# Two one-pass products with ones in place of one fp32 product, for the squares of eight attention heads

## The chip, the cores and the metric

The kernel runs on one core of a Trainium2 chip. The metric is the device time of one execution in microseconds (us). Before the change three runs took 1630.22, 1630.38 and 1631.73 us, so the median is 1630.38 us.

The engines are named as the profile names them: PE is TensorE, with PEld its weight loads; DVE is VectorE; ACT is ScalarE; POOL is GpSimd; SP is the engine that issues the DMA loads of the weights.

## What is computed

Two transformer-like blocks run one after the other on 512 tokens of width 1024 in fp32. The change lies in the first block's gated attention (the HGRN2 branch). It has 8 heads of width 128. The output `o` of each head is normalised by the root of its mean square over the head's 128 channels, and then gated:

```python
def rmsnorm(x, g):
    xf = x.astype(jnp.float32)
    y = xf * lax.rsqrt(jnp.mean(xf * xf, axis=-1, keepdims=True) + EPS)
    return (y * g.astype(jnp.float32)).astype(x.dtype)

# in hgrn2_branch, o is (tokens, heads, 128):
o = hgrn2_chunkwise(q, k, v, log_f)
o = rmsnorm(o, norm_g) * jax.nn.silu(zo)
```

## The kernel before

All activations lie transposed, channels on the 128 partitions and the 512 tokens along a row. So the mean over a head's channels is a sum over partitions. PE forms it: a 128x128 matrix of ones times the squares gives the sum of the squares, on every partition at once.

Large matrix products are made from halves. A weight panel `raw` (128x1024) is loaded by SP's DMA. ACT rounds it to an upper half `w_hi` of type fp32r (`upper`, L1538), and POOL subtracts that from `raw` to give the lower half `w_lo` (`panel_lower` and `lower`, L830). PE then makes three one-pass fp32r products, w_hi by h_hi (L897), w_hi by h_lo (L898) and w_lo by h_hi (L905). A dense product (`dense`, `products`) of one panel is 24 such matmuls of 128x512. Products between fp32 operands, as in the attention itself, take several passes; the trace shows each as two weight loads and two matmuls.

The order of work is written out by hand for every engine, with semaphores between them. For the attention, PE runs a loop over the first six heads i, then two heads written out. One turn is: `head_levels(i)` (scores by levels, L1014 to L1055), two dense products that project head i+1 (`head_in`), `head_values(i)` (the head's output in PSUM bank 6, L1064 and L1069), a dense product that projects head i+2, `head_sum(i)` (the product with ones, L1076), and one more dense product. In the written-out part head 6 has other dense products around its sum, and head 7 has `up(0, 2)` ahead of it.

Beside this, ACT and DVE prepare the next head. DVE runs `head_prepare(i + 1)`: from cumulated log gates it forms, for nine jobs j in turn (JOBS is 1, 2, 4, 8, "k", 16, 32, 64, "q"), an exponent (`exponent`, L2293 and L2294, or L2287), which ACT turns into a decay (`head_decays`, L1638), and which DVE then multiplies on to keys and queries (`weigh`, L2318 and L2319, or L2306 and L2310). ACT squares the output of head i in the middle of this, ahead of job 32 (`head_square`, L1665), into the tile `sq`. Its semaphore `hsq_made` is what `head_sum` waits for. After the sum, ACT takes the inverse root into the tile `rstd` (`head_root`: a table load, Ln at L1669, a table load, Exp at L1671), and DVE applies it in `head_on` (L2384, L2388).

The sum itself is one fp32 matmul:

```python
pe.wait_ge(hsq_made, i + 1)
pe.matmul(bank[7][:], ones[:], hsq, start=True, stop=True).then_inc(hss_done, 1)
```

Of the kernel before, what the change touches and what calls it, by code (L numbers as in the profile page):

```python
# [17 lines left out]
F32 = mybir.dt.float32  # L18
F32R = mybir.dt.float32r
U8 = mybir.dt.uint8  # L20
ALU = mybir.AluOpType
ACT = mybir.ActivationFunctionType

P = 128
S = 512
# [15 lines left out]
HH = 8  # L41
# [4 lines left out]
JOBS = [1, 2, 4, 8, "k", 16, 32, 64, "q"]  # L46
# [180 lines left out]
class Steps:  # L227
# [5 lines left out]
    def link(self, ins):  # L233
        self.n = self.n + 1
        ins.then_inc(self.sem, 1)
        self.eng.wait_ge(self.sem, self.n)
# [27 lines left out]
def two_blocks(nc, A, out, stop=None):  # L264
    ctx = ExitStack()
    with ctx:
        def sem(name):
            return ctx.enter_context(nc.semaphore(name))


        place = [(nc.sbuf_base + ROW // 2 - 1) // ROW * ROW + ROW // 2]

        def sb(name, shape, dt, at=None):
            size = 1
            for n in shape[1:]:
                size *= n
            size = (size * (1 if dt == U8 else 4) + 63) // 64 * 64
            if at is None:
                at = place[0]
                place[0] += size  # L280
            else:
                at, place_end = at[0], at
                place_end[0] += size
            return nc.alloc_sbuf_tensor_at(name, shape, dt, offset=at)
# [9 lines left out]
        ones = sb("ones", [P, P], F32)  # L294
# [4 lines left out]
        keep_at = place[0]  # L299
        keep = sb("keep", [P, S], F32)  # L300
        cap = sb("cap", [P, P], F32)
        sq = sb("sq", [P, 2, S], F32)
        rstd = sb("rstd", [P, S], F32)
        hf = sb("hf", [P, 2, S], F32)
# [7 lines left out]
        def area(offset):  # L312
            return [base + offset]
# [3 lines left out]
        a = area(0)  # L317
# [5 lines left out]
        a = area(H_AT)  # L323
# [14 lines left out]
        qk = sb("qk", [P, NMASK - 2, S], F32, a)  # L338

        vf, on = hf[:, 1, :], hf[:, 0, :]  # L340
        zo, hsq = sq[:, 1, :], sq[:, 0, :]
        hrs = rstd[:]
        end_h = a[0]

        a = area(16 * K)
# [14 lines left out]
        a = area(87 * K)  # L360
        wsT = sb("wsT", [P, GG, P], F32, a)
        end_g = a[0]
        a = area(H_AT)
# [6 lines left out]
        a = area(0)  # L370
# [8 lines left out]
        a = area(0)  # L379
# [44 lines left out]
        a = area(MQ_AT)  # L424
# [9 lines left out]
        a = area(0)  # L434
# [30 lines left out]
        a = area(0)  # L465
# [6 lines left out]
        bank = [ctx.enter_context(nc.psum_tensor(f"bank{b}", [P, S], F32)) for b in range(8)]  # L472
# [47 lines left out]
        kv_done = sem("kv_done")  # L520
        av_done = sem("av_done")
        hsq_made = sem("hsq_made")
        hss_done = sem("hss_done")
        hrs_made = sem("hrs_made")
        on_made = sem("on_made")
# [103 lines left out]
        def aux_released(eng, b, n, i=0, per=0):  # L629
            if not isinstance(i, int) or n + i * per > 0:  # L630
                eng.wait_ge(aux_free[b], n + i * per)
# [242 lines left out]
        def _(pe):  # L874
# [91 lines left out]
            for k in range(DT):  # L966
                mm = pe.matmul(bank[0][:], w_lo[:, 0, k * P:(k + 1) * P], h_hi[:, k, :], start=False,
                               stop=(k == DT - 1))
# [25 lines left out]
            for g in range(GG):  # L994
                aux_released(pe, 4 + g, AUX_G[4 + g] + 1)
                for n in range(NT):
                    if g == 0:
                        pe.wait_ge(vn_made, n + 1)
                    mm = pe.matmul(bank[4 + g][:, n * P:(n + 1) * P], vn[:, n, g * P:(g + 1) * P], wsT[:, g, :],
                                   start=True, stop=True, skip_group_check=True)  # L1000
# [71 lines left out]

            def head_sum(i):
                aux_released(pe, 7, AUX_H[7] + 2, i, H_AUX[7])
                pe.wait_ge(hsq_made, i + 1)
                pe.matmul(bank[7][:], ones[:], hsq, start=True, stop=True).then_inc(hss_done, 1)  # L1076

            def up(i, n):
                if n % 4 == 1:
# [447 lines left out]
        def _(act):  # L1527
# [134 lines left out]

            def head_square(i):
                act.wait_ge(av_done, i + 1)
                act.activation(hsq, bank[6][:], ACT.Square).then_inc(hsq_made, 1)  # L1665

            def head_root(i):
                act.wait_ge(hss_done, i + 1)
# [483 lines left out]
        def _(dve):  # L2152
# [111 lines left out]
            def chunks(ap):  # L2264
                return ap.rearrange("p (c s) -> p c s", s=CHUNK)

            def head_prepare(i):
                dve.wait_ge(soft_made, i + 1)
                if not isinstance(i, int) or i > 0:
                    dve.wait_ge(level_done, i * NMASK)  # L2270
                zf = bank[H_T % RING][:]

                link(dve.scalar_tensor_tensor(lf[:], zf, 0.0, lt[:], ALU.min, ALU.subtract))
                dve.tensor_tensor(kk[:], lf[:], zf, ALU.subtract).then_inc(taken[H_T % RING], 1)
                link(dve.tensor_tensor_scan(cum[:], keep[:], lf[:], 0.0, ALU.mult, ALU.add))

                def exponent(j):
                    if j in (0, JQ):
                        return
                    if j >= 3:  # L2280
                        dve.wait_ge(qk_made, i * NJ + (j - 2))
                    elif not isinstance(i, int) or i > 0:
                        dve.wait_ge(qk_made, i * NJ)
                    if j == JK:
                        e, c = chunks(ee[:, j % 3, 0:STATE]), chunks(cum[:, 0:STATE])
                        total = c[:, :, CHUNK - 1:CHUNK].to_broadcast([P, NT - 1, CHUNK])
                        dve.tensor_tensor(e, total, c, ALU.subtract).then_inc(expo_made, 1)  # L2287
                    else:
                        h = JOBS[j]
                        e1, e2 = halves(ee[:, j % 3, :], h)  # L2290
                        c1, c2 = halves(cum[:], h)
                        mid = c1[:, :, :, h - 1:h].to_broadcast([P, NT, P // (2 * h), h])
                        dve.tensor_tensor(e1, mid, c1, ALU.subtract)  # L2293
                        dve.tensor_tensor(e2, c2, mid, ALU.subtract).then_inc(expo_made, 1)  # L2294

                def weigh(j):
                    dve.wait_ge(decay_made, i * NJ + (j + 1))
                    if j == 0:
                        tile_taken(dve, H_T + 1, i, H_N)
                        e = ee[:, 0, 0:S // 2].rearrange("p (n b s) -> p n b s", n=NT, s=1)  # L2300
                        o = qx[:, :, P:PAIR].rearrange("p n (b s) -> p n b s", s=1)
                        dve.tensor_tensor(o, e, q_half(1), ALU.mult).then_inc(qk_made, 1)
                    elif j == JK:
                        if not isinstance(i, int) or i > 0:
                            dve.wait_ge(kd_turned, i)
                        dve.tensor_tensor(kd[:], ee[:, j % 3, 0:STATE], kk[:, 0:STATE], ALU.mult).then_inc(qk_made, 1)  # L2306
                    elif j == JQ:
                        if not isinstance(i, int) or i > 0:
                            dve.wait_ge(av_done, i)
                        dve.tensor_tensor(chunks(qd[:]), chunks(eq[:]), qq[:, 1:NT, :], ALU.mult).then_inc(qk_made, 1)  # L2310
                    else:
                        h = JOBS[j]
                        if j == 1:
                            dve.wait_ge(k_made, i + 1)
                        e1, e2 = halves(ee[:, j % 3, :], h)
                        o1, o2 = halves(qk[:, LEVELS.index(h) - 1, :], h)
                        k1, _ = halves(kk[:], h)
                        dve.tensor_tensor(o1, e1, k1, ALU.mult)  # L2318
                        dve.tensor_tensor(o2, e2, q_half(h), ALU.mult).then_inc(qk_made, 1)  # L2319
                exponent(1)  # L2320
                for j in range(NJ):
                    if j + 2 < NJ:
                        exponent(j + 2)
                    weigh(j)

            def head_masks(i):
                turns = 0
# [45 lines left out]
            def head_states(i):  # L2373
                dve.wait_ge(kv_done, i + 1)
                link(dve.tensor_copy(state[:, 0, :], bank[5][:, 0:P]))
                link(dve.scalar_tensor_tensor(state[:, 1, :], state[:, 0, :], eq[:, P - 1:P], bank[5][:, P:2 * P],
                                              ALU.mult, ALU.add))
                dve.scalar_tensor_tensor(state[:, 2, :], state[:, 1, :], eq[:, 2 * P - 1:2 * P],
                                         bank[5][:, 2 * P:3 * P], ALU.mult, ALU.add).then_inc(aux_free[5], 1)

            def head_on(i):

                dve.wait_ge(hrs_made, i + 1)
                dve.scalar_tensor_tensor(on, bank[6][:], col("hg_norm_g", 0), hrs, ALU.mult,  # L2384
                                         ALU.mult).then_inc(aux_free[6], 1)
                dve.wait_ge(aux_free[6], AUX_H[6] + 2 + i * H_AUX[6])
                tile_taken(dve, H_T + 3, i, H_N)
                dve.tensor_tensor(on, on, zo, ALU.mult).then_inc(on_made, 1)  # L2388
# [9 lines left out]
            def heads(i):  # L2398
                head_masks(i)
                head_states(i)  # L2400
                head_prepare(i + 1)
                head_on(i)
                if not isinstance(i, int):
                    head_lower(i)
# [2 lines left out]
            head_masks(HH - 1)  # L2407
            head_lower(HH - 2)
            head_states(HH - 1)
            head_on(HH - 1)  # L2410
            head_lower(HH - 1)

# [723 lines left out]
```

## Time and profile before

| | |
|---|---|
| median of three runs | 1630.38 us |
| the profiled execution | 1633.42 us |
| its span, first to last instruction | 1631.7 us |
| mean granted clock of PE | 0.996 |
| PE busy | 1607.3 us (99%) |
| DVE busy | 1002.5 us (61%) |
| ACT busy | 872.8 us (53%) |
| POOL busy | 777.4 us (48%) |
| the heads' products with ones | 128.9 to 343.8 us of the span |

The profiled execution took 1633.42 us, of which 1631.7 us lie between the first and the last instruction and 1.7 us around them. It is 3.04 us (0.19%) above the median of the three runs. A busy share is an average over the whole execution. The heads fill only a part of it (their products with ones lie between 128.9 and 343.8 us), so that part has to be looked at in windows of its own. Starts of matmuls are modelled: after a pause a row of PE can begin at the same moment as the weight load before it, and the distance between the next two rows tells better when the stream runs again.

### The profile page before, as it was taken

What the parts mean: (1) busy time and instruction counts of PE and PEld (TensorE: products, weight loads), DVE (VectorE), ACT (ScalarE), POOL (GpSimd) and SP (SyncE); (2) the same over time, 40 slices, a digit from 0 to 9 for tenths busy, and PEclk for the clock granted to TensorE, in tenths of its full rate; (3) what the DMA queues carried; (4) which work ended last, traced back from release to release, by engine and by line L of the source; (5) the groups of instructions that cost most, each with busy time, mean ns of one, the idle gap of its engine ahead of it and who ended that gap; (6) DMA issues with size and microseconds to landing.
All of it is one profiled execution on the core that took longest, in us unless ns stands there. A gap on an engine that the chain in (4) does not pass through costs nothing.

```text
span 1631.7 us, 23120 instructions
## 1 busy us (share of the span) xinstructions
PE 1607.3 (99%) x8079; PEld 1353.0 (83%) x8079; DVE 1002.5 (61%) x1565; ACT 872.8 (53%) x1187; POOL 777.4 (48%) x966
## 2 busy tenths in 40 slices
PE   8999999999999999999999999999999999999998
PEld 6888888888888898989897788888888887888886
DVE  4467666631114676758587957447447548688677
ACT  5467777753334544444466645445444446754675
POOL 7453343346656495867679535635635633000000
PEclk9999999999999999999999999999999999999999
DMA  7222221123333233232424222422422413332311
GB/s 210 78 78 64 64 77 58 46 64 116 92 109 98 78 94 113 78 116 78 128 64 117 77 65 78 116 65 78 116 65 66 117 64 92 92 93 68 110 60 62
DMA packets 249053, 143.00 MB, mean 88 GB/s; under 512 B 6161, under 2 KB 245522, under 8 KB 248978
## 3 DMA queue, kind: packets, MB, share of 16 engines
q1 hardware_dynamic: 248978, 142.00, 30.2%
q8 instruction: 46, 0.75, 0.2%
q14 instruction: 29, 0.24, 0.0%
HBM read 139.89 MB, written 2.10 MB: 87 GB/s over the span
## 4 chain that ended last, share of the span: by engine, by line
PE 74%; DVE 3%; issue 1%; POOL 1%; ACT 1%; DVEq 0%; ACTq 0%
PE bank L897 17%; PE bank L898 17%; PE bank L905 17%; PE bank L1177 3%; PE bank L1182 2%; PE bank L1180 2%; PE bank L888 1%; PE bank L890 1%; PE bank L889 1%; PE bank L1305 1%; PE bank L1286 1%; PE bank L1288 1%; PE bank L1287 1%; PE bank L1431 1%; PE bank L1433 1%
## 5 line engine op out<-in xcount | busy, mean ns | idle before, releaser
L830 POOL TENSOR_TENSOR w_lo<-raw,w_hi 128x256 fp32r<-128x256 f32 x864 | 704.8, 848 | 551.7 <-ACT w_hi L1538 521.1
L897 PE MATMUL bank<-h_hi,w_hi 128*128 128x512 f32 x1252 | 497.1, 397 | 0.0
L898 PE MATMUL bank<-h_lo,w_hi 128*128 128x512 f32 x1252 | 487.9, 390 | 0.0
L1538 ACT ACTIVATE w_hi<-raw 128x1024 fp32r<-128x1024 f32 x232 | 243.5, 1054 | 317.8 <-PE bank L905 263.9
L905 PE MATMUL bank<-h_hi,w_lo 128*128 128x512 f32 x1252 | 309.8, 389 | 0.0
L897 PEld LDWEIGHTS bank<-h_hi,w_hi 128*128 128x128 f32 x1252 | 235.1, 188 | 54.1 <-issue 6.0
L898 PEld LDWEIGHTS bank<-h_lo,w_hi 128*128 128x128 f32 x1252 | 235.1, 188 | 51.9 <-issue 4.1
L905 PEld LDWEIGHTS bank<-h_hi,w_lo 128*128 128x128 f32 x1252 | 235.0, 188 | 49.3 <-issue 0.5
L1177 PE MATMUL bank<-f_hi,w_hi 128*128 128x256 f32 x448 | 127.7, 285 | 6.3 <-DVE xT L2575 5.3
L1180 PE MATMUL bank<-f_lo,w_hi 128*128 128x256 f32 x448 | 126.7, 283 | 0.0
L1182 PE MATMUL bank<-f_hi,w_lo 128*128 128x256 f32 x448 | 126.7, 283 | 0.0
L2439 DVE TENSOR_TENSOR xT<-xT,bank 128x512 f32<-128x512 f32 x70 | 45.4, 682 | 88.7 <-PE bank L905 53.2
L1177 PEld LDWEIGHTS bank<-f_hi,w_hi 128*128 128x128 f32 x448 | 85.9, 192 | 8.2 <-issue 7.9
L1180 PEld LDWEIGHTS bank<-f_lo,w_hi 128*128 128x128 f32 x448 | 85.9, 192 | 0.2
L1182 PEld LDWEIGHTS bank<-f_hi,w_lo 128*128 128x128 f32 x448 | 85.9, 192 | 0.0
L830 POOL TENSOR_TENSOR w_lo<-ss,w_hi 128x256 fp32r<-128x256 f32 x64 | 61.4, 989 | 31.9 <-ACT w_hi L1767 31.6
L2423 DVE TENSOR_TENSOR gated<-sg,bank 128x512 f32<-128x512 f32 x16 | 11.0, 687 | 104.6 <-PE bank L905 104.3
L2575 DVE TENSOR_TENSOR xT<-xT,bank 128x256 f32<-128x256 f32 x112 | 46.2, 418 | 38.9 <-PE bank L1182 37.9
L2889 DVE TENSOR_TENSOR w_lo<-raw,w_hi 128x1024 fp32r<-128x1024 f32 x40 | 48.5, 1214 | 0.0
L1638 ACT ACTIVATE ee<-ee 128x512 f32<-128x512 f32 (+1 forms) x56 | 33.5, 613 | 27.8 <-DVE ee L2294 22.1
L1043 PE MATMUL bank<-qk 128*128 128x64 f32 (+1 forms) x384 | 42.5, 265 | 0.0
L1043 PEld LDWEIGHTS bank<-qk 128*128 128x128 f32 (+1 forms) x384 | 41.7, 183 | 0.8 <-DVE hf L2384 0.3
(471 smaller groups left out, 2858.4 us busy)
## 6 DMA issues: line engine op xcount, KB each, us to landing
raw<-in_w_ff SPq DMA_DIRECT2D x64, 512.0 KB, 4.1
raw<-in_w_in SPq DMA_DIRECT2D x56, 512.0 KB, 3.7
raw<-in_m_w_in SPq DMA_DIRECT2D x48, 512.0 KB, 3.9
raw<-in_r_w_in SPq DMA_DIRECT2D x24, 512.0 KB, 3.8
raw<-in_m_w_out SPq DMA_DIRECT2D x16, 512.0 KB, 3.3
raw<-in_r_w_out SPq DMA_DIRECT2D x16, 384.0 KB, 3.0
raw<-in_w_up_b SPq DMA_DIRECT2D x8, 512.0 KB, 4.1
raw<-in_w_out SPq DMA_DIRECT2D x8, 512.0 KB, 4.1
```

What stands on the lines that cost most here:

```text
L830: return pool.tensor_tensor(w_lo[:, s, part], full, w_hi[:, s, part].bitcast(F32), ALU.subtract)
L897: pe.matmul(dst, w_hi[:, s, c], hi[:, k, :], start=(k == 0), stop=False)
L898: pe.matmul(dst, w_hi[:, s, c], lo[:, k, :], start=False, stop=False)
L905: mm = pe.matmul(dst, w_lo[:, s, c], hi[:, k, :], start=False, stop=(k == kt - 1))
L1043: mm = pe.matmul(dst.rearrange("p (b t) -> p b t", t=h), qk[:, m - 2, c], right, start=True, stop=True, skip_group_check=True)
L1177: pe.matmul(dst, w_hi[:, s, at], f_hi[:, form, k, :], start=(k == 0 and (name in ("p1", "p2", "p5") or r == 2)), stop=False, skip_group_ch ...
L1180: pe.matmul(dst, w_hi[:, s, at], f_lo[:, form, k, :], start=False, stop=False, skip_group_check=True)
L1182: mm = pe.matmul(dst, w_lo[:, s, at], f_hi[:, form, k, :], start=False, stop=(k == NC - 1), skip_group_check=True)
L1538: act.activation(w_hi[:, p % RING, :], raw[:, p % RING, :], ACT.Copy).then_inc(hi_ready[p % RING], 1)
L2439: dve.tensor_tensor(xT[:, j, :], xT[:, j, :], bank[t % RING][:], ALU.add).then_inc(taken[t % RING], 1)
L2575: ins = dve.tensor_tensor(x, x, src[:, left], op)
L2889: dve.tensor_tensor(w_lo[:, q, :], raw[:, q, :], w_hi[:, q, :].bitcast(F32), ALU.subtract).then_inc(lo_ready[q], 1)
```

## The change

The squares are split into two halves of type fp32r. ACT now squares the head's output twice, once in fp32 into `rstd` (which is free at that time) and once rounded to fp32r into `hsq_hi`, which takes the place that the squares had. DVE subtracts the second from the first and gives `hsq_lo`, a tile of its own. This subtraction (`head_square_low`) waits for `hsq_made`, and it stands in DVE's order behind the weighing of job 32; for the last head it stands ahead of `head_on`. PE no longer waits for `hsq_made` but for DVE's new semaphore `hsq_split`. Then it makes two fp32r products with ones, which add up in bank 7.

```diff
-        zo, hsq = sq[:, 1, :], sq[:, 0, :]
-        hrs = rstd[:]
+        zo = sq[:, 1, :]
+        hsq_hi = sb("hsq_hi", [P, S], F32R, [sq_at])
+        hsq_lo = sb("hsq_lo", [P, S], F32R, a)
+        hrs = hsq = rstd[:]
...
             def head_sum(i):
                 aux_released(pe, 7, AUX_H[7] + 2, i, H_AUX[7])
-                pe.wait_ge(hsq_made, i + 1)
-                pe.matmul(bank[7][:], ones[:], hsq, start=True, stop=True).then_inc(hss_done, 1)
+                pe.wait_ge(hsq_split, i + 1)
+                ones_r = ones[:].bitcast(F32R)
+                pe.matmul(bank[7][:], ones_r, hsq_hi[:], start=True, stop=False)
+                pe.matmul(bank[7][:], ones_r, hsq_lo[:], start=False, stop=True).then_inc(hss_done, 1)
...
             def head_square(i):
                 act.wait_ge(av_done, i + 1)
-                act.activation(hsq, bank[6][:], ACT.Square).then_inc(hsq_made, 1)
+                act.activation(hsq, bank[6][:], ACT.Square)
+                act.activation(hsq_hi[:], bank[6][:], ACT.Square).then_inc(hsq_made, 1)
...
-            def head_prepare(i):
+            def head_square_low(i):
+                dve.wait_ge(hsq_made, i + 1)
+                dve.tensor_tensor(hsq_lo[:], hsq, hsq_hi[:].bitcast(F32), ALU.subtract).then_inc(hsq_split, 1)
+
+            def head_prepare(i, before=None):
...
                     weigh(j)
+                    if j == JOBS.index(32) and before is not None:
+                        head_square_low(before)
...
-                head_prepare(i + 1)
+                head_prepare(i + 1, i)
...
             head_states(HH - 1)
+            head_square_low(HH - 1)
             head_on(HH - 1)
```

On DVE, in the loop over the heads, the end of `head_prepare` stood before as follows (`qk` is the weighed keys and queries, `ee` a decay; the weighing of job 32 is the pair of 128x8x32, that of job 64 the pair of 128x4x64):

```order
L2318 TENSOR_TENSOR qk<-ee,kk 128x8x32 [waits decay_made]
L2319 TENSOR_TENSOR qk<-ee,qx 128x8x32
L2297 REGISTER_ALU
L2318 TENSOR_TENSOR qk<-ee,kk 128x4x64 [waits decay_made]
L2319 TENSOR_TENSOR qk<-ee,qx 128x4x64
L2297 REGISTER_ALU
L2310 TENSOR_TENSOR qd<-eq,qx 128x384 [waits av_done,decay_made]
L2384 SCALAR_TENSOR_TENSOR hf<-bank,cols,rstd 128x512 [waits hrs_made]
```

And in the changed kernel (lines have moved by 11 or 13, the subtraction is L2276):

```order
L2329 TENSOR_TENSOR qk<-ee,kk 128x8x32 [waits decay_made]
L2330 TENSOR_TENSOR qk<-ee,qx 128x8x32
L2276 TENSOR_TENSOR hsq_lo<-rstd,hsq_hi 128x512 [waits hsq_made]
L2308 REGISTER_ALU
L2329 TENSOR_TENSOR qk<-ee,kk 128x4x64 [waits decay_made]
L2330 TENSOR_TENSOR qk<-ee,qx 128x4x64
L2308 REGISTER_ALU
L2321 TENSOR_TENSOR qd<-eq,qx 128x384 [waits av_done,decay_made]
L2397 SCALAR_TENSOR_TENSOR hf<-bank,cols,rstd 128x512 [waits hrs_made]
```

The subtraction has come in between the weighing of job 32 and that of job 64; nothing else on DVE has changed places.

On PE, in the same loop, the sum stood between two dense products and waited for ACT:

```order
L905 MATMUL bank<-h_hi,w_lo 128x512 [waits lo_ready0]
L905 MATMUL bank<-h_hi,w_lo 128x512 x7
L1076 MATMUL bank<-sq,ones 128x512 [waits hsq_made,aux_free7]
L897 MATMUL bank<-h_hi,w_hi 128x512 [waits hi_ready1,taken1]
L898 MATMUL bank<-h_lo,w_hi 128x512
```

In the changed kernel two matmuls stand there, and the first waits for DVE:

```order
L909 MATMUL bank<-h_hi,w_lo 128x512 [waits lo_ready0]
L909 MATMUL bank<-h_hi,w_lo 128x512 x7
L1081 MATMUL bank<-hsq_hi,ones 128x512 [waits hsq_split,aux_free7]
L1082 MATMUL bank<-hsq_lo,ones 128x512
L901 MATMUL bank<-h_hi,w_hi 128x512 [waits hi_ready1,taken1]
L902 MATMUL bank<-h_lo,w_hi 128x512
```

The place of the sum among PE's products is the same; what it waits for has moved from ACT's square to DVE's subtraction.

## Rows read from the trace of the kernel before

**Rows 1.** The page, its part 1: busy time, share, instructions of each engine.

```profile
PE 1607.3 (99%) x8079; PEld 1353.0 (83%) x8079; DVE 1002.5 (61%) x1565; ACT 872.8 (53%) x1187; POOL 777.4 (48%) x966
```

**Rows 2.** Busy time by stretch: stretch, its length, each engine's busy us; PEclk.

```profile
163.00:204.00 41.00, 41.00 (x237) 35.56 (x236) 24.94 (x55) 30.77 (x41) 14.12 (x21) 1.00 0.22 64
```

**Rows 3.** Line L1076: duration ns min/median/max, first and last start.

```profile
L1076 PE MATMUL bank<-sq,ones x16: 590/590/591, 129.1 to 343.2; 128*128 128x512 f32 x16
```

**Rows 4.** Timeline of PE around the third head's sum: start, us, instruction.

```profile
193.53 1.02 PE L1076 MATMUL bank<-sq,ones 128*128 128x512 f32 x2
193.98 0.80 PE L897 MATMUL bank<-h_hi,w_hi 128*128 128x512 f32 x1
194.62 0.40 PE L898 MATMUL bank<-h_lo,w_hi 128*128 128x512 f32 x1
```

**Rows 5.** Timeline of PEld at the sums of head 2 and head 6.

```profile
193.30 0.41 PEld L1076 LDWEIGHTS bank<-sq,ones 128*128 128x128 f32 x2
...
322.19 0.41 PEld L1076 LDWEIGHTS bank<-sq,ones 128*128 128x128 f32 x2
```

**Rows 6.** Timeline of PE where ones meet halves already (second block).

```profile
952.47 0.39 PE L1318 MATMUL bank<-st_hi,ones 128*128 128x512 f32 x1
952.70 0.39 PE L1320 MATMUL bank<-st_lo,ones 128*128 128x512 f32 x1
952.92 0.33 PE L1318 MATMUL bank<-st_hi,ones 128*128 128x384 f32 x1
```

**Rows 7.** Timeline of DVE at the third head's sum, and at head 6's.

```profile
185.16 0.81 DVE L2302 TENSOR_TENSOR qx<-ee,qx 128x256 f32<-128x256 f32 x1 [2.83 <-ACT ee L1629]
186.00 0.42 DVE L2293 TENSOR_TENSOR ee<-cum 128x256 f32<-128x256 f32 x1
...
193.14 0.42 DVE L2319 TENSOR_TENSOR qk<-ee,qx 128x256 f32<-128x256 f32 x1
193.48 0.42 DVE L2318 TENSOR_TENSOR qk<-ee,kk 128x256 f32<-128x256 f32 x1
...
194.15 0.55 DVE L2310 TENSOR_TENSOR qd<-eq,qx 128x384 f32<-128x384 f32 x1
...
322.38 0.41 DVE L2318 TENSOR_TENSOR qk<-ee,kk 128x256 f32<-128x256 f32 x1
```

**Rows 8.** Lines L2394 and L2175 of DVE, two fp32 tiles from SBUF each.

```profile
L2394 DVE TENSOR_TENSOR o_lo<-hf,o_hi x8: 692/693/758, 136.3 to 348.7; 128x512 f32 x6, 128x512 fp32r<-128x512 f32 x2
...
L2175 DVE TENSOR_TENSOR rstd<-rstd,sq x16: 682/690/1232, 501.4 to 1620.0; 128x512 f32<-128x512 f32 x16
```

**Rows 9.** Timeline of ACT at the third head's sum.

```profile
190.07 0.58 ACT L1665 ACTIVATE sq<-bank 128x512 f32<-128x512 f32 x1
190.99 0.63 ACT L1638 ACTIVATE ee<-ee 128x512 f32<-128x512 f32 x1 [0.35 <-DVE ee L2294]
...
195.56 0.69 ACT L1669 ACTIVATE rstd<-bank,small 128x512 f32<-128x512 f32 x1
```

**Rows 10.** Timeline of POOL in the same stretch.

```profile
183.55 2.14 POOL L830 TENSOR_TENSOR w_lo<-raw,w_hi 128x256 fp32r<-128x256 f32 x3
194.33 3.06 POOL L830 TENSOR_TENSOR w_lo<-raw,w_hi 128x256 fp32r<-128x256 f32 x4 [8.64 <-ACT w_hi L1538]
```

**Rows 11.** Timeline of DVE, PE: PE waits for a lower half (second block).

```profile
1357.24 1.22 DVE L2691 TENSOR_TENSOR my_lo<-og,my_hi 128x512 fp32r<-128x512 f32 x1
...
1358.51 0.50 PE L1368 MATMUL bank<-my_hi,w_hi 128*128 128x512 f32 x1 [0.59 <-DVE my_lo L2691]
1358.85 0.40 PE L1369 MATMUL bank<-my_lo,w_hi 128*128 128x512 f32 x1
```

**Rows 12.** Timelines of PEld and ACT in the part behind the loop.

```profile
327.92 1.19 PEld L1043 LDWEIGHTS bank<-qk 128*128 128x128 f32 x10 [0.27 <-DVE hf L2384]
...
337.51 0.60 ACT L1665 ACTIVATE sq<-bank 128x512 f32<-128x512 f32 x1 [5.02 <-PE bank L1069]
...
342.55 0.41 PEld L1076 LDWEIGHTS bank<-sq,ones 128*128 128x128 f32 x2
```

More of the change, by code:

```diff
@@ L301, in two_blocks @@
         cap = sb("cap", [P, P], F32)
+        sq_at = place[0]
         sq = sb("sq", [P, 2, S], F32)
@@ L522, in two_blocks @@
         hsq_made = sem("hsq_made")
+        hsq_split = sem("hsq_split")
         hss_done = sem("hss_done")
```

## The prediction

> **What bounds the kernel now.** I read the busy times of the page first: PE works 1607.3 of 1631.7 us, and no other engine comes near it [rows 1]. In the stretch of the heads this is stricter still: PE is busy in all 41.00 us of the 41 looked at, at full granted clock (1.00 of full speed, 2.4 GHz), while DVE has 24.94 us of work in them and ACT 30.77 [rows 2]. So a microsecond taken from PE there shortens the kernel, a microsecond of waiting put into PE lengthens it, and work for ACT and DVE costs nothing as long as PE doesn't wait for it. Then I read the timelines around one product with ones, the third head's. The eight products show as 16 records, two for each [rows 3], and from the third head to the seventh they repeat every (322.19 - 193.30) / 4 = 32.22 us [rows 5].
>
> **The product itself, on PE.** The fp32 product starts at 193.53. The next dense product has a first matmul whose start is drawn too early, but its second one starts at 194.62 [rows 4], and one-pass matmuls of 512 columns stand 0.23 us apart (952.47, 952.70, 952.92) [rows 6]; so the stream goes on at 194.62 - 0.23 = 194.39, and the fp32 product holds PE for 194.39 - 193.53 = 0.86 us. The same rows show what takes its place, since the second block already multiplies ones by halves: two one-pass products take 952.92 - 952.47 = 0.45 us. The gain is 0.86 - 0.45 = 0.41 us a head, and for eight heads 3.28 us, if PE waits for nothing.
>
> **The new wait.** PE asks for the sum when its weights would be loaded, at 193.30 [rows 5]. Before, the squares were ready by then: ACT's square ran from 190.07 to 190.65 [rows 9]. Now PE waits for DVE's subtraction. DVE has no gap in front of it: its weighings follow one another, that of job 32 has its second half at 193.14, and that of job 64 starts at 193.48 [rows 7]. The subtraction takes this place, so it starts at 193.48, 0.18 us after PE has begun to ask. Its own length isn't in the trace; a subtraction of two 128x512 fp32 tiles from SBUF took 0.69 us, with fp32r output up to 0.76 [rows 8], and the very tiles that it reads, `rstd` and the first half of `sq`, were added in 0.68 at best and 1.23 at worst [rows 8]. I take 0.69, since POOL rests then (below), and the subtraction ends at 193.48 + 0.69 = 194.17.
>
> What PE makes of such a wait is shown in the second block: a lower half ended on DVE at 1357.24 + 1.22 = 1358.46, and the matmul behind the one that had waited stands at 1358.85 [rows 11], so the stream began at 1358.85 - 0.23 = 1358.62, which is 0.16 us after DVE's end. Here it begins at 194.17 + 0.16 = 194.33 in place of 193.53: a wait of 0.80 us. Behind it the two products end at 194.33 + 0.45 = 194.78, and before, the fp32 product ended at 194.39. **A head with this wait loses 0.39 us** in place of gaining 0.41.
>
> The offset is the same in each turn, for PE and DVE are both released by PE's own earlier products (the value projection of the next head, which ACT copies before it forms the decays). Head 6 shows it at the other end: PE asks at 322.19, job 64 starts at 322.38, 0.19 us later [rows 5, 7]. So heads 0 to 6, seven of the eight, wait. A delay of PE doesn't close the gap in the next turn, since DVE is then released later by the same delay.
>
> **Head 6** gets a little back: behind its sum only four tiles of weights follow, and PE then waited 0.27 us for DVE's L2384 [rows 12]. That one hangs on ACT's root, not on PE's delay, so up to 0.27 us is swallowed; the weight loads' idle time is not all idle time of the array, so I take half, 0.13. **Head 7** has no wait: its squares start on ACT at 337.51, two squares and a subtraction (0.60 + 0.60 + 0.69) are done by about 339.5, and PE asks at 342.55 [rows 12]. It gains the 0.41.
>
> **What lies beside.** ACT's second square, some 0.6 us a head (5 us in all), falls into its own waits: behind the square it stood idle 0.35 us for DVE's exponent, and the next decay at 190.99 [rows 9] moves by less than 0.2 us, with 1.8 us to go until DVE weighs with it. The root at 195.56 [rows 9] waits for its table, not for the sum: the sum's last product would start at 194.56 and last 0.39 [rows 6], done at 194.95. So ACT doesn't come later, nor does `head_on`. On DVE the weighing of job 64 and the query part, from 193.48 and 194.15 [rows 7], move by 0.69 us; PE needs the first at the end of the next head's levels, behind another dense product, and the second in the next head's values, which come later still; and what stands next on DVE, `head_on`, waits for ACT's root anyway. No DMA is moved, and the queue of SP and of POOL has the same instructions in the same order.
>
> POOL is the cover of the 0.69 us. Its next panel starts at 194.33 [rows 10], behind ACT's rounding of that panel, which doesn't move. The subtraction is over 0.16 us before. That closeness matters, for two-source work of DVE gets longer where POOL works: L2302 took 0.81 us, and the next instructions of 128x256 took 0.42 [rows 7], and POOL's panel lay beside the former until 183.55 + 2.14 = 185.69 [rows 10]. The Trainium skill (SBUF — State Buffer, "SBUF: two separate sides") says that a DVE instruction with two SBUF inputs and a GpSimd one exclude each other, and that the one that starts first keeps the port to its end. By that rule the subtraction, which starts first, takes 0.69 us and the sum below stands; come too late, it would be held for a whole instruction of POOL. The trace agrees: L2302, issued while POOL was at work, ended at 185.97, 0.28 us after POOL's panel, as if it had moved its data only then [rows 7, 10].
>
> **The sum.** Heads 0 to 5: 6 x 0.39 = +2.34. Head 6: 0.39 - 0.13 = +0.26. Head 7: -0.41. Together +2.2 us on the profiled execution: 1633.42 + 2.2 = 1635.6, whose span would be 1633.9. This execution lies 3.04 us above the median of the runs, and the change is added to that median: 1630.38 + 2.2 = **1632.6 us**. The bounds: with no wait anywhere 8 x 0.41 = -3.3 us; with the longest length of the subtraction in the rows, 1.23 us, each of the seven loses 0.54 us more, +3.8, so +6.0 us.
>
> **The rivals.**
> The subtraction comes in time, and the gain is whole: 1630.38 - 3.3 = 1627.1 us. For it: DVE is busy for only 24.94 of 41 us [rows 2]. Against it: these idle times lie elsewhere; ahead of the subtraction DVE works in one piece from 185.16 [rows 7]. It would need DVE to be 0.85 us earlier or more, and nothing in the change moves it so. Something in between, with half of the wait gone, would be no change to be measured.
>
> The subtraction meets POOL's panel: slower. Place: DVE between job 32 and job 64 in the loop; price 1.23 in place of 0.69 us, so +0.54 a head and 1632.6 + 3.8 = 1636.4 us. It decides from the point where DVE starts it after 194.33, or POOL begins before 194.17. For it: 0.16 us is all that lies between them, and the same two tiles took up to 1.23 us elsewhere [rows 8]. Against it: POOL's start hangs on ACT's rounding and that on DVE's exponent ahead of the subtraction, none of which the change delays.
>
> The wait is dearer than the one row shows: slower. If DVE's end reaches PE 0.10 us later than in rows 11, or the subtraction starts one completion later, each head loses 0.15 us more, about +1.1 us, 1633.7 us. One sample of the restart is thin evidence, and a term that counts seven times needs only this much.
>
> **How the numbers follow.** What this kernel's runs can tell from no change is 0.2%, 3.26 us; the first case, +2.2 us, is 0.13% and lies within. Chances: the forecast 0.70; in time 0.05; POOL's panel 0.11; the dearer wait 0.11; half of the wait gone 0.03. Slower by over 0.2%, from 1633.64 us: 0.11 + 0.11 = 0.22. Faster, below 1627.12 us: 0.04, since the whole gain is hardly over that bound. Within: 0.74. The likeliest case alone would run from 1631.4 to 1633.6 us (0.1 us a head either way, and the runs' own spread). The range of 8 in 10 has to take in the dearer wait and a part of POOL's, and at the lower end runs that happen to be short and a part of the wait gone: 1629.9 to 1635.2 us.
>
> **What would show it.** The trace of the changed kernel should have two matmuls with ones per head, 0.23 us apart; PE should show seven waits of about 0.8 us for DVE's subtraction and none in the last head; the subtraction should start 0.2 us after PE has come to it and take 0.69 us; ACT's root and `head_on` should stand where they stood in the turn. The turn should grow from 32.22 to 32.6 us. I am wrong if the turn gets shorter (the subtraction is earlier than I read), if it is over 32.8 us (POOL, or the restart), or if the granted clock falls below 1.00 in this stretch behind the new waits.

## The result, and the profile after

The changed kernel took 1632.72 us, the median of 20 runs (1632.40 to 1634.77), against 1630.49 us for 20 runs of the kernel before (1630.20 to 1631.90). The ratio is 1.0014, with a 95% interval of 1.0008 to 1.0020. So it is 2.2 us slower, which is less than the 0.2% that the prediction counted as a change.

The profiled execution took 1632.75 us. Its span, 1631.0 us, is shorter than that of before (1631.7 us), although the kernel is slower. The first line of the heads shows why (each head's four transposes of the values; duration ns min/median/max, first and last start). First the kernel before, then the changed one:

```profile
L1014 PE MATMUL bank<-ident,hf x32: 270/272/273, 103.2 to 326.4; 128*128 128x128 f32 x32
```

```profile
L1018 PE MATMUL bank<-ident,hf x32: 270/272/273, 100.8 to 327.1; 128*128 128x128 f32 x32
```

In the changed kernel's profile the heads begin at 100.8, 2.4 us earlier, in a part that the change doesn't touch. From the first head to the last one it took 327.1 - 100.8 = 226.3 us, and before 326.4 - 103.2 = 223.2. The stretch that the change touches has become 3.1 us longer; the spans hide it behind a start that differs from one execution to the next. The granted clock goes with that difference. Here are 14 to 20 us, before and after (length, each engine's busy us, then PE's granted clock, DMA share, GB/s):

```profile
14.00:20.00 6.00, 4.98 (x23) 4.31 (x22) 4.09 (x7) 4.01 (x7) 4.17 (x7) 0.50 0.73 190
```

```profile
14.00:20.00 6.00, 4.67 (x34) 3.98 (x33) 4.98 (x9) 5.32 (x9) 5.29 (x8) 1.00 0.86 202
```

In the execution of before PE stood at 0.50 of full speed there, 1.2 GHz, and in the changed kernel's at 2.4 GHz. In the 4 us ahead of that PE had been busy for 2.13 us in the one and 1.55 us in the other; why the clock fell in the one is not shown. All ten profiles of this document fit: the first head came at 100.5 to 100.8 us in the seven whose clock was 1.00 over the first 20 us, at 102.0 in the two with 0.91, and at 103.2 in the one with 0.84. From here on I compare stretches, not spans.

The products and the subtraction in the changed kernel, with those who waited:

```profile
L1081 PE MATMUL bank<-hsq_hi,ones x8: 389/468/468, 127.5 to 343.1; 128*128 128x512 f32 x8
its engine sat idle before it (us, times) until:
  issue: 7.1, 7
  DVE hsq_lo L2276: 4.4, 7
...
L2276 DVE TENSOR_TENSOR hsq_lo<-rstd,hsq_hi x8: 680/683/691, 126.7 to 339.0; 128x512 fp32r<-128x512 f32 x8
```

There are eight pairs, and PE waited for DVE seven times. (The 4.4 us are the gaps between the modelled ends and starts of matmuls; the rows of the timeline give the whole wait.) Around the third head's sum, PE, PEld, DVE, POOL and ACT of the changed kernel, which answer to [rows 4, 5, 7, 9, 10]:

```profile
191.80 0.39 PE L909 MATMUL bank<-h_hi,w_lo 128*128 128x512 f32 x1
192.82 0.47 PE L1081 MATMUL bank<-hsq_hi,ones 128*128 128x512 f32 x1 [0.63 <-DVE hsq_lo L2276]
193.12 0.40 PE L1082 MATMUL bank<-hsq_lo,ones 128*128 128x512 f32 x1
193.36 0.40 PE L901 MATMUL bank<-h_hi,w_hi 128*128 128x512 f32 x1
...
192.79 0.19 PEld L1081 LDWEIGHTS bank<-hsq_hi,ones 128*128 128x128 f32 x1 [1.02 <-issue]
...
290.81 0.19 PEld L1081 LDWEIGHTS bank<-hsq_hi,ones 128*128 128x128 f32 x1 [1.02 <-issue]
...
191.99 0.68 DVE L2276 TENSOR_TENSOR hsq_lo<-rstd,hsq_hi 128x512 fp32r<-128x512 f32 x1
192.59 0.42 DVE L2329 TENSOR_TENSOR qk<-ee,kk 128x256 f32<-128x256 f32 x1
192.93 0.42 DVE L2330 TENSOR_TENSOR qk<-ee,qx 128x256 f32<-128x256 f32 x1
193.26 0.55 DVE L2321 TENSOR_TENSOR qd<-eq,qx 128x384 f32<-128x384 f32 x1
...
192.84 3.66 POOL L834 TENSOR_TENSOR w_lo<-raw,w_hi 128x256 fp32r<-128x256 f32 x4 [8.64 <-ACT w_hi L1544]
...
194.07 0.69 ACT L1676 ACTIVATE rstd<-bank,small 128x512 f32<-128x512 f32 x1
```

The last matmul ahead of the sum starts at 191.80, so PE is free for the sum at 191.80 + 0.23 = 192.03. The subtraction starts at 191.99 and ends at 192.67. The second product starts at 193.12, so the first really began at 193.12 - 0.23 = 192.89: the wait is 192.89 - 192.03 = 0.86 us. The products then hold PE until the next one starts at 193.36, 0.47 us. Against the fp32 product's 0.86 us a waiting head loses 0.86 + 0.47 - 0.86 = 0.47 us. The turn of the loop agrees: (290.81 - 192.79) / 3 = 32.67 us, 0.45 more than the 32.22 of [rows 5].

Behind the loop, the four transposes of head 7 and its sum, PE, first before, then after:

```profile
326.05 0.60 PE L1014 MATMUL bank<-ident,hf 128*128 128x128 f32 x4
342.78 1.02 PE L1076 MATMUL bank<-sq,ones 128*128 128x512 f32 x2
```

```profile
326.82 0.60 PE L1018 MATMUL bank<-ident,hf 128*128 128x128 f32 x4
343.12 0.39 PE L1081 MATMUL bank<-hsq_hi,ones 128*128 128x512 f32 x1
343.34 0.39 PE L1082 MATMUL bank<-hsq_lo,ones 128*128 128x512 f32 x1
```

This stretch went from 342.78 - 326.05 = 16.73 to 343.12 - 326.82 = 16.30 us: 0.43 us came back, about what head 6 had lost. The rows in it that decide are DVE's second mask pair and PE's transposes of the decayed keys, before and after; the rows of after begin with the first load of L1047, which stood at 327.92 before, as L1043 [rows 12]:

```profile
330.30 0.44 DVE L2347 COPY_PREDICATED sd<-mask,bank 128x128 f32<-128x128 uint8 x1
330.80 0.31 PEld L1050 LDWEIGHTS bank<-ident,kd 128*128 128x128 f32 x3
```

```profile
328.40 2.81 PEld L1047 LDWEIGHTS bank<-qk 128*128 128x128 f32 x24
...
330.63 0.45 DVE L2360 COPY_PREDICATED sd<-mask,bank 128x128 f32<-128x128 uint8 x1
331.13 0.31 PEld L1054 LDWEIGHTS bank<-ident,kd 128*128 128x128 f32 x3
```

In both kernels PE starts these transposes 0.05 to 0.06 us after DVE's mask has freed the bank. So PE was not the bound there: DVE was, and DVE's masks of head 7 follow `head_on`, which follows ACT's root. Head 7's transposes of the values had come 326.82 - 326.05 = 0.77 us later than before; 328.40 - 327.92 = 0.48 us of that were left at L1047 and 331.13 - 330.80 = 0.33 us at the keys.

The account of the profiles: seven waiting heads 7 x 0.45 = +3.1 us, returned behind head 6 -0.43, the cheaper product of head 7 -0.40; together +2.3 us, and the runs say +2.2.

### The profile page after: what moved, and what is told of

It reads as the page before. It is cut to its first block, busy times and chain, and to the rows that moved or that the text cites. A ratio compares the mean times of both kernels' runs of the same rounds, so it can differ in the third digit from the quotient of the medians.

```text
span 1631.0 us, 23136 instructions
## 1 busy us (share of the span) xinstructions
PE 1600.5 (98%) x8079; PEld 1348.2 (83%) x8079; DVE 1007.3 (62%) x1573; ACT 875.7 (54%) x1195; POOL 782.8 (48%) x966
## 4 chain that ended last, share of the span: by engine, by line
PE 75%; DVE 2%; issue 1%; POOL 1%; ACT 0%; DVEq 0%
PE bank L901 17%; PE bank L902 17%; PE bank L909 17%; PE bank L1183 3%; PE bank L1188 3%; PE bank L1186 3%; PE bank L892 1%; PE bank L894 1%; PE bank L893 1%; PE bank L1311 1%; PE bank L1294 1%; PE bank L1292 1%; PE bank L1293 1%; PE bank L1437 1%; PE bank L1438 1%
## 5 line engine op out<-in xcount | busy, mean ns | idle before, releaser
L1047 PE MATMUL bank<-qk 128*128 128x64 f32 (+1 forms) x384 | 42.3, 265 | 0.0
L1047 PEld LDWEIGHTS bank<-qk 128*128 128x128 f32 (+1 forms) x384 | 41.7, 183 | 0.5
```

The source lines that it names most:

```text
L1047: mm = pe.matmul(dst.rearrange("p (b t) -> p b t", t=h), qk[:, m - 2, c], right, start=True, stop=True, skip_group_check=True)
```

## The experiments

Theory 1: the change loses by PE's wait for the subtraction and gains by the product, turn by turn. Theory 2: the added work of ACT and DVE lengthens their chain. Theory 3: two one-pass products cost PE as much there as the fp32 one. All edits are made to the changed kernel.

**The subtraction earlier.**

```diff
                     if j + 2 < NJ:
                         exponent(j + 2)
+                    if j == JOBS.index(16) and before is not None:
+                        head_square_low(before)
                     weigh(j)
-                    if j == JOBS.index(32) and before is not None:
-                        head_square_low(before)
```

Expected: 

> The subtraction stands between the exponent of job 64 and the weighing of job 16, two weighings (1.35 us) earlier than in the change; everything else as changed. Theory 1 (the loss is PE's wait for the subtraction): PE finds it done, the loop's turn is 32.22 - 0.40 = 31.8 us, heads 0 to 5 and 7 gain 0.40 us each, head 6 nothing since PE is stopped behind it by DVE anyway: 1630.5 - 2.8 = 1627.7 us. Theory 2 (the added work of ACT and DVE lengthens their chain): no faster than the change, 1632.7 us. Theory 3 (two one-pass products cost PE as much as the fp32 one here): 1630.5 us.

Measured: 1628.39 us against 1630.51, ratio 0.9983 (0.9974 to 0.9992); its runs spread from 1627.54 to 1629.19. PEld and DVE at the third head's sum:

```profile
191.32 0.19 PEld L1081 LDWEIGHTS bank<-hsq_hi,ones 128*128 128x128 f32 x1
191.55 0.19 PEld L1082 LDWEIGHTS bank<-hsq_lo,ones 128*128 128x128 f32 x1
191.78 0.19 PEld L901 LDWEIGHTS bank<-h_hi,w_hi 128*128 128x128 f32 x1
...
190.16 0.69 DVE L2276 TENSOR_TENSOR hsq_lo<-rstd,hsq_hi 128x512 fp32r<-128x512 f32 x1
```

The subtraction ends at 190.85, PE asks at 191.32, and the loads run on 0.23 us apart with no pause. The same work, moved 1.35 us within DVE's order, turns the loss into a gain: this version computes the whole and is faster than both kernels. Its median lies 0.7 us above the 1627.7 of theory 1. The profiled execution (1628.97 us) is one of its longer ones, with the first head at 102.0 us and a clock of 0.91 over the first 20 us; from the first head on it is as short as that of the last experiment below (237.4 and 237.5 us), which took 1627.46. That the start makes all its longer runs long is likely, but not shown.

**The wait with the old product.**

```diff
                 pe.wait_ge(hsq_split, i + 1)
-                ones_r = ones[:].bitcast(F32R)
-                pe.matmul(bank[7][:], ones_r, hsq_hi[:], start=True, stop=False)
-                pe.matmul(bank[7][:], ones_r, hsq_lo[:], start=False, stop=True).then_inc(hss_done, 1)
+                pe.matmul(bank[7][:], ones[:], hsq, start=True, stop=True).then_inc(hss_done, 1)
```

Expected: 

> The squares, the rounded squares and the subtraction as in the change, and PE waits for the subtraction, but the product is the old fp32 one of the whole squares. Theory 1: a wait of 0.86 us without the cheaper product, turn 32.22 + 0.86 = 33.08 us, six heads 5.2 us, head 6 between 0 and 0.4 us, head 7 nothing: 1635.7 to 1636.1 us. Theory 3: the product makes no difference, 1632.7 us.

Measured: 1635.75 us, ratio 1.0029 (1.0019 to 1.0040). The wait, with the added work of ACT and DVE, costs 5.2 us.

**The work without the wait.**

```diff
-                pe.wait_ge(hsq_split, i + 1)
-                ones_r = ones[:].bitcast(F32R)
-                pe.matmul(bank[7][:], ones_r, hsq_hi[:], start=True, stop=False)
-                pe.matmul(bank[7][:], ones_r, hsq_lo[:], start=False, stop=True).then_inc(hss_done, 1)
+                pe.wait_ge(hsq_made, i + 1)
+                pe.matmul(bank[7][:], ones[:], hsq, start=True, stop=True).then_inc(hss_done, 1)
...
             def head_root(i):
                 act.wait_ge(hss_done, i + 1)
+                act.wait_ge(hsq_split, i + 1)
```

Expected: 

> ACT's second square and DVE's subtraction are made as in the change and at the same place, but PE makes the old fp32 product and waits for the squares alone (ACT's root asks for the subtraction, which is long done). Theory 1: as before, 1630.5 us, turn 32.22 us. Theory 2: the added work costs what the change lost plus what the product won, about 5 us: 1635 to 1636 us.

Measured: 1630.70 us, ratio 1.0000 (0.9991 to 1.0009). Its line of transposes of the values:

```profile
L1018 PE MATMUL bank<-ident,hf x32: 270/272/273, 100.6 to 323.8; 128*128 128x128 f32 x32
```

From 100.6 to 323.8 are 223.2 us, as before to a tenth. Eight squares on ACT and eight subtractions on DVE are free, and theory 2 falls.

**The products without the wait.**

```diff
-                pe.wait_ge(hsq_split, i + 1)
+                pe.wait_ge(hsq_made, i + 1)
                 ones_r = ones[:].bitcast(F32R)
                 pe.matmul(bank[7][:], ones_r, hsq_hi[:], start=True, stop=False)
-                pe.matmul(bank[7][:], ones_r, hsq_lo[:], start=False, stop=True).then_inc(hss_done, 1)
+                pe.matmul(bank[7][:], ones_r, hsq_hi[:], start=False, stop=True).then_inc(hss_done, 1)
...
-                    if j == JOBS.index(32) and before is not None:
-                        head_square_low(before)
...
-            head_square_low(HH - 1)
```

Expected: 

> Two one-pass products, both of the rounded squares, PE waiting for ACT only; the subtraction is left out, so the sum counts the upper half twice. Theory 1: as with the early subtraction, turn 31.8 us, 1627.7 us. Theory 3: 1630.5 us.

Measured: 1627.66 us, ratio 0.9980 (0.9971 to 0.9989). The products gain 2.85 us, as theory 1 has it, and theory 3 falls. The parts fit: the wait with the work +5.2 and the products -2.85 make +2.4, and the change measured +2.2. (The work by itself, +0.2 and within the noise, is in the +5.2 already. The parts needn't add up exactly, since head 6 swallows a loss up to a bound.)

**The wait by doses.** The subtraction stands behind the weighing of job 64, of job 16, and behind the query part:

```diff
-                    if j == JOBS.index(32) and before is not None:
+                    if j == JOBS.index(64) and before is not None:
```

Expected: 

> The subtraction one weighing later than in the change, behind that of job 64, so it starts 0.67 us later, just before POOL's next panel. Theory 1: PE's wait grows to 0.86 + 0.67 = 1.53 us, the loop's turn to 32.22 + 1.53 - 0.40 = 33.35 us; six heads 6 x 1.13 = 6.8, head 6 0.7 after its reserve of 0.45, head 7 -0.4: 1637.6 us. The subtraction still takes 0.69 us if the engine that starts first keeps the port (it starts 0.2 us ahead of POOL); if any overlap with POOL lengthens it, about 1.2 us and 1641 us.

Measured: 1637.55 us against 1630.64, ratio 1.0043 (1.0028 to 1.0058). The subtraction took 0.68 to 0.69 us in all eight heads.

```diff
-                    if j == JOBS.index(32) and before is not None:
+                    if j == JOBS.index(16) and before is not None:
```

Expected: 

> The subtraction one weighing earlier than in the change, behind that of job 16, so it starts 0.67 us earlier. Theory 1: PE's wait shrinks from 0.86 to 0.19 us and the turn to 32.22 + 0.19 - 0.40 = 32.01 us; six heads -1.3, head 6 0, head 7 -0.4: 1628.8 us. If the wait were paid as a whole or not at all, 1632.7 or 1627.7 us.

Measured: 1628.68 us, ratio 0.9987 (0.9978 to 0.9996). From the first head to the last product it needs 238.5 us (100.6 to 339.1), 1.1 more than with the place ahead of job 16, as the forecasts of 1628.8 and 1627.7 have it.

```diff
-                    if j == JOBS.index(32) and before is not None:
+                    if j == JQ and before is not None:
```

Expected: 

> The subtraction behind the last weighing (the query part), some 1.1 us later than in the change, where POOL is at work on its panel. This is the rival 'the subtraction meets POOL's panel'. If POOL's overlap lengthens it, it takes 1.2 us or more in place of 0.69 and PE's wait is 0.86 + 1.1 + 0.5 = 2.5 us, turn 34.3 us, 1630.5 + 6 x 2.1 + 1.6 - 0.4 = 1644 us. If POOL's overlap does nothing, the wait is 2.0 us, turn 33.8 us, 1641 us.

Measured: 1640.60 us, ratio 1.0060 (1.0044 to 1.0075). So the time follows the place of the subtraction step by step: 1628.7, 1632.7, 1637.6 and 1640.6 us. The last one is the rival of POOL's panel. The subtraction's line there, and DVE and POOL at the third head's sum:

```profile
L2276 DVE TENSOR_TENSOR hsq_lo<-rstd,hsq_hi x8: 684/686/693, 127.5 to 346.6; 128x512 fp32r<-128x512 f32 x8
```

```profile
194.67 0.55 DVE L2321 TENSOR_TENSOR qd<-eq,qx 128x384 f32<-128x384 f32 x1
195.14 0.69 DVE L2276 TENSOR_TENSOR hsq_lo<-rstd,hsq_hi 128x512 fp32r<-128x512 f32 x1
...
194.85 3.66 POOL L834 TENSOR_TENSOR w_lo<-raw,w_hi 128x256 fp32r<-128x256 f32 x4 [8.65 <-ACT w_hi L1544]
```

The subtraction starts 0.29 us inside POOL's panel and still takes 0.69 us; none of the eight took more. It is POOL's panel that took 3.66 us, against 3.06 in [rows 10]. The time is that of a wait with no lengthening, 1641 us.

**Head 6 alone late.**

```diff
+                    if j == JOBS.index(16) and before is not None and not isinstance(before, int):
+                        head_square_low(before)
                     weigh(j)
-                    if j == JOBS.index(32) and before is not None:
+                    if j == JOBS.index(32) and before is not None and isinstance(before, int):
                         head_square_low(before)
```

Expected: 

> The early place (ahead of the weighing of job 16) in the six heads of the loop, the change's place for head 6 alone. Theory: PE is stopped behind head 6 by DVE's masks of head 7, which hang on ACT's root and not on PE, so the wait of 0.86 us at head 6 costs nothing: as with the early place in all heads, 1627.7 to 1628.4 us, and the rows from head 6's sum to head 7's take 0.86 us less than there plus that wait. If it isn't swallowed: 0.86 us more than with the early place in all heads, 1628.5 to 1629.2 us.

Measured: 1627.91 us, ratio 0.9983 (0.9974 to 0.9992). Runs of one kernel spread over more than 0.86 us, so the rows decide. First the version with the early place in all heads, then this one:

```profile
L1018 PE MATMUL bank<-ident,hf x32: 270/272/273, 102.0 to 322.3; 128*128 128x128 f32 x32
...
L1082 PE MATMUL bank<-hsq_lo,ones x8: 389/389/389, 128.1 to 339.4; 128*128 128x512 f32 x8
```

```profile
L1018 PE MATMUL bank<-ident,hf x32: 270/272/275, 100.5 to 321.8; 128*128 128x128 f32 x32
...
L1082 PE MATMUL bank<-hsq_lo,ones x8: 389/389/398, 126.6 to 338.0; 128*128 128x512 f32 x8
```

Up to head 7's transposes this one needs 221.3 us in place of 220.3, which is the wait at head 6. From there to the last product it needs 16.2 in place of 17.1, and the whole stretch is 237.5 against 237.4 us. What PE lost at head 6, its waits for DVE behind it had already cost it.

## Why the prediction was right

The direction, the place and the size came out: 1632.6 us was forecast and 1632.72 measured. Step by step:

- **PE bounds the heads.** Right. Work for ACT and DVE changed nothing (1630.70 us with all of it and no wait), and each wait of PE in the loop came back in the time. The granted clock stayed at 1.00 from 110 to 345 us, behind the new waits too.
- **The product, 0.86 to 0.45 us.** Right: 0.47 us behind the wait (192.89 to 193.36), 0.46 with no wait (191.32 to 191.78 in the early place), and 2.85 us for the whole when nothing waits. The bound of -3.3 us was a little too far, since head 6 can give nothing.
- **The wait, 0.80 us, in seven heads.** Right in place and number, a little small: 0.86 us. The subtraction took 0.68 us, as taken from [rows 8]. The restart was mis-sized: 0.22 us from DVE's end to the first product (192.67 to 192.89) where the one sample of [rows 11] gave 0.16. That made 0.45 in place of 0.39 us a turn, +0.4 us over six heads. It is the rival of the dearer wait, at less than half of the strength that was given to it. Why the restart takes longer here was not tried and stays open.
- **Head 6, +0.26 us.** Wrong in size: it came out near nothing. I had read only the first of two waits of PE behind it, that for L2384 [rows 12], and had taken half of its 0.27 us. The rows give the whole of it, 0.77 - 0.48 = 0.29 us, and 0.48 - 0.33 = 0.15 us more at the second, for DVE's mask pair, which hangs on the same chain. The last experiment shows with a wait of its own that a loss at head 6 is swallowed behind it.
- **Head 7, -0.41 us.** Right: 0.40, no wait.
- **What lies beside.** Right: ACT's root starts 2.03 us after PE came to the sum before (193.53 and 195.56 [rows 4, 9]) and 2.04 after (192.03 and 194.07). POOL's longer panel was needed by nobody in time to matter: with all the added work and no wait it took 3.65 us too (POOL's row at 191.74), and the time was that of before.

Two of the errors are opposite, +0.4 and -0.26 us, so the sum of +2.2 was better than its terms. The profiles' own account gives +2.3.

The rival in which the subtraction comes in time did not happen, though its price of -3.3 us is near to what the runs give when nothing waits: -2.85 us, and -2.1 in the early place. The rival of POOL's panel did not happen either, and its mechanism was wrong for this place: DVE's subtraction isn't lengthened when it comes in a row of DVE's work, POOL's panel is. The other case is in [rows 7, 10]: L2302, issued by a DVE that stood idle while POOL was at work, was held. The Trainium skill (SBUF — State Buffer, "SBUF: two separate sides") gives the ports that DVE and POOL share to whoever starts first, for that whole instruction. The rows agree as to L2302, and as to DVE's instruction at 192.59, which started ahead of POOL's panel (192.84) and kept its 0.42 us. They go further for the two that started after the panel by its record: those at 192.93 and 193.26 kept their lengths of 0.42 and 0.55 us as well.

## What to carry to other kernels

When a bound engine's operand gets a new producer, the gain is decided by where that producer stands in its own queue against the moment at which the bound engine asks: here 0.4 us a head to win and 0.45 to lose lay 0.86 us of DVE's order apart, and moving one instruction 1.35 us forward turned +2.2 us into -2.1. Read that moment from the rows (the next free slot of the bound engine, the last instruction ahead of the new one, its length, the restart), and follow a delay behind the loop to the next places where the bound engine waits for something else: if that doesn't hang on the delay, it swallows it, as behind head 6. Compare the stretch that was changed and not the spans of two profiles, which differed here by 2.4 us in a part that was the same, and look at the granted clock there.

## What the runs showed that was not expected

POOL's panel of four instructions at the sums took 3.66 us in place of 3.06 where DVE's row of two-source work ran on further into it, and DVE lost nothing by it. The end of the panel goes with the end of DVE's row: at the third head it came 197.39 - 194.70 = 2.69 us after it before [rows 7, 10], 196.50 - 193.81 = 2.69 us in the changed kernel, and 198.51 - 195.83 = 2.68 us with the subtraction behind the query part. It looks as if POOL moved its data only when DVE's row was over; no run here tries that by itself. And two profiled executions reached the first head at 103.2 and at 100.8 us with the same instructions before it, with the granted clock at 1.2 GHz for some 6 us of the first.
